# Masking the attention weights straight from PSUM on VectorE, without ScalarE's copy, in an eight-core decoder layer

## The diff under test

The ScalarE step that copies the turned weights (8 heads x 128 columns of bf16) from PSUM to SBUF is gone. Both VectorE multiplies read the PSUM bank instead of the copy, one into each half of `pc_sb`. They wait for the transposes, and for the product of the block before, which reads `pc_sb`. TensorE may write the bank again once the second multiply is done; before, once the copy was.

```diff
@@ program_pe, turned
             m.then_inc(p_t, 1)
-            free[b] = (a_pt, n + 1)
+            free[b] = (d_mk, 2 * n + 2)
@@ program_act
-        def turned(step):
-            n = step[1]
-            act.wait_ge(p_t, n + 1)
-            if n:
-                act.wait_ge(p_pv, n)
-            act.h.activation(pc_sb[:, 1, :, :].rearrange("p h q -> p (h q)"), BANK["t", n].bitcast(BF16),
-                             AF.Copy).then_inc(a_pt, 1)
...
@@ program_dve
         def masked(step):
             n = step[1]
-            dve.wait_ge(a_pt, n + 1)
+            dve.wait_ge(p_t, n + 1)
+            if n:
+                dve.wait_ge(p_pv, n)
+            pt = BANK["t", n].bitcast(BF16).rearrange("p (h q) -> p h q", h=8)
             for kb in range(2):
-                dve.h.tensor_tensor(pc_sb[:, kb, :, :], pc_sb[:, 1, :, :],
-                                    tri_sb[:, 1 - kb, :].unsqueeze(1).to_broadcast([128, 8, 128]),
-                                    ALU.mult).then_inc(d_mk, 1)
+                dve.h.tensor_tensor(pc_sb[:, kb, :, :], pt, tri_sb[:, 1 - kb, :].unsqueeze(1).to_broadcast([128, 8, 128]),
+                                    ALU.mult).then_inc(d_mk, 1)
```

More of the change, by code:

```diff
@@ L292, in build_program @@
     a_q, a_z, a_u, a_lv = [semaphore(n) for n in ("a_q", "a_z", "a_u", "a_lv")]
-    a_lrs, a_ex, a_pt, a_y = [semaphore(n) for n in ("a_lrs", "a_ex", "a_pt", "a_y")]
+    a_lrs, a_ex, a_y = [semaphore(n) for n in ("a_lrs", "a_ex", "a_y")]
     d_con, d_bp, d_ap, d_a, d_dn = [semaphore(n) for n in ("d_con", "d_bp", "d_ap", "d_a", "d_dn")]
@@ L952, in weighted @@
                              AF.Copy).then_inc(a_y, 1)
-        do = {"sq": sq, "rs": rs, "up": up, "k": k, "q": q, "z": z, "u": u, "ln": ln, "X": exps, "T": turned,
-              "PV": weighted}
+        do = {"sq": sq, "rs": rs, "up": up, "k": k, "q": q, "z": z, "u": u, "ln": ln, "X": exps, "PV": weighted}
         act.h.dma_start(out=cvec_sb[:, :], in_=cvec_d).then_inc(c_cvec, 16)
```

## The program it belongs to

```python
def sliding_window_sink_attention(q, k, v, sinks):
    ...
    kw, vw = band(k), band(v)
    scores = jnp.einsum('bnqgrd,bnkgd->bngrqk', qb, kw,
                        preferred_element_type=jnp.float32) * (HEAD_DIM ** -0.5)
    ...
    in_window = (rel >= 0) & (rel < WINDOW)
    ...
    scores = jnp.where(mask, scores, -jnp.inf)
    m = jnp.maximum(jnp.max(scores, axis=-1, keepdims=True), sink)
    p = jnp.exp(scores - m)
    p = p / (jnp.sum(p, axis=-1, keepdims=True) + jnp.exp(sink - m))
    out = jnp.einsum('bngrqk,bnkgd->bnqgrd', p.astype(v.dtype), vw)
    return out.reshape(b, s, ATTN_WIDTH)
```

## Where the time went without the edit

| | |
|---|---|
| time, median of 3 runs | 1217.1 us |
| the profiled execution | 1215.12 us, span 1213.6 us |
| TensorE busy | 1185.8 us (98%) |
| VectorE busy | 535.4 us (44%) |
| ScalarE busy | 428.7 us (35%) |
| GpSimd busy | 189.2 us (16%) |
| mean granted TensorE clock, by core | 0.993 to 0.996 |
| ScalarE's copy of the turned weights (L944) | 16 times, 16.4 us |

### Profiler output for the unedited kernel

How to read it: one execution, slowest core, us unless ns; L and a number is a source line. 1 busy time by engine, 2 the same in 40 slices (tenths; PEclk the granted TensorE clock), 3 DMA queues, 4 the chain that set the end, 5 groups by cost and what they waited for, 6 DMA issues and landing times.

```text
span 1213.6 us, 17823 instructions; the slowest of 8 cores (1212.1 to 1213.6 us)
## 1 busy us (share of the span) xinstructions
PE 1185.8 (98%) x6457; PEld 587.7 (48%) x6457; DVE 535.4 (44%) x915; ACT 428.7 (35%) x567; POOL 189.2 (16%) x216
## 2 busy tenths in 40 slices
PE   6899999999999999999999999999999999999997
PEld 3466666655444444444444444444444444444444
DVE  4422332244337763275743377542667422332235
ACT  3321011123455532457233565324573133102113
POOL 0010000000001431124300024311143000000000
PEclk9999999999999999999999999999999999999999
DMA  8589544443555447745464554478445254855645
GB/s 172 107 140 184 94 67 66 73 69 51 83 78 84 67 65 118 118 64 79 73 97 72 86 75 68 75 107 121 70 63 86 43 84 76 132 82 87 115 79 140
DMA packets 36644, 109.46 MB, mean 90 GB/s; under 512 B 4048, under 2 KB 10704, under 8 KB 36560
## 3 DMA queue, kind: packets, MB, share of 16 engines
q0 software_dynamic: 23504, 90.55, 50.1%
q1 hardware_dynamic: 12912, 17.74, 5.5%
q10 hardware_dynamic: 144, 0.03, 0.0%
HBM read 190.45 MB, written 8.39 MB: 164 GB/s over the span
## 4 chain that ended last, share of the span: by engine, by line
PE 90%; DVE 4%; ACT 2%; issue 2%; DMA 1%; POOL 0%; DVEq 0%; SPq 0%; ACTq 0%; POOLq 0%
PE psf L612 25%; PE psf L616 24%; PE psf L636 23%; PE psm L819 4%; PE psm L730 2%; PE psm L753 2%; PE psm L664 2%; PE psm L742 2%; DVE pc_sb L1091 2%; DMA wf_sb<-wup 1%; DVE hm_sb L984 1%; PE ps_s L767 1%; PE psm L782 1%; PE psm L794 1%; PE psm L715 1%
## 5 line engine op out<-in xcount | busy, mean ns | idle before, releaser
L612 PE MATMUL psf<-h_sb,wf_sb 128*128 128x512 bf16 (+1 forms) x1464 | 324.3, 364 | 1.6 <-DMA wf_sb<-wup 1.6
L616 PE MATMUL psf<-h_sb,wf_sb 128*128 128x512 bf16 (+1 forms) x1464 | 324.1, 364 | 0.0
L636 PE MATMUL psf<-a_sb,wf_sb 128*128 128x512 bf16 (+2 forms) x1606 | 313.5, 353 | 0.1
L1005 DVE TENSOR_TENSOR a_sb<-silu_sb,psf 128x512 bf16<-128x512 bf16 (+1 forms) x198 | 127.1, 643 | 418.9 <-PE psf L616 316.9
L888 ACT ACTIVATE silu_sb<-psf 128x512 bf16<-128x512 f32 (+1 forms) x198 | 110.9, 561 | 339.5 <-PE psf L612 330.6
L636 PEld LDWEIGHTS psf<-a_sb,wf_sb 128*128 128x128 bf16 x1606 | 153.5, 98 | 147.9 <-issue 1.4
L616 PEld LDWEIGHTS psf<-h_sb,wf_sb 128*128 128x128 bf16 x1464 | 143.3, 98 | 150.9
L612 PEld LDWEIGHTS psf<-h_sb,wf_sb 128*128 128x128 bf16 x1464 | 140.3, 98 | 145.7 <-issue 5.1
L1014 DVE SCALAR_TENSOR_TENSOR x_sb<-psf,x_sb 128x512 f32<-128x512 f32 (+2 forms) x152 | 91.2, 605 | 157.3 <-PE psf L636 157.0
L507 POOL DMA_DIRECT2D wf_sb<-wup x84 | 45.4, 541 | 516.6 <-PE psf L616 315.7
L863 ACT ACTIVATE sq_sb<-x_sb 128x2048 bf16<-128x2048 f32 x26 | 49.5, 1905 | 143.1 <-PE psm L664 104.0
(11 more groups left out here) (100 smaller groups left out, 820.0 us busy)
## 6 DMA issues: line engine op xcount, KB each, us to landing
wf_sb<-wup POOLq DMA_DIRECT2D x84, 512.0 KB, 6.0
wf_sb<-wdn POOLq DMA_DIRECT2D x31, 704.0 KB, 7.8
wm_sb<-win POOLq DMA_DIRECT2D x24, 512.0 KB, 7.1
wm_sb<-wout POOLq DMA_DIRECT2D x16, 512.0 KB, 6.6
outT<-x_sb SPq DMA_DIRECT2D x24, 256.0 KB, 3.7
x_sb<-xT SPq DMA_DIRECT2D x2, 2048.0 KB, 19.4
x_sb<-xT SPq DMA_DIRECT2D x8, 384.0 KB, 7.5
wm_sb<-wup POOLq DMA_DIRECT2D x4, 512.0 KB, 9.2
```

What stands on the lines that cost most here:

```text
L612: m = pe.h.matmul(pg[:, 0:n], w[:, 0, d, :], h_sb[:, d, c0:c0 + n], start=d == 0, stop=d == 7)
L616: m = pe.h.matmul(pu[:, 0:n], w[:, 1, d, :], h_sb[:, d, c0:c0 + n], start=d == 0, stop=d == 7)
L636: m = pe.h.matmul(po[:, 0:n], w[:, l, k * 128:(k + 1) * 128], a_sb[:, l, c0:c0 + n], start=l == 0, stop=l == 10)
L1005: dve.h.tensor_tensor(a_sb[:, lf % 11, c0:c0 + n], silu_sb[:, g % 2, 0:n], BANK["up", g][:, 0:n], ALU.mult).then_inc(d_a, 1)
```

## Timing with the edit

The edit hardly moved the run time (-0.15%).

| | before | after |
|---|---|---|
| time, median | 1215.83 us | 1213.82 us |
| ratio to before, 95% interval | | 0.9985 (0.9978 to 0.9991) |
| span of the profiled execution | 1213.6 us | 1211.8 us |
| TensorE busy | 1185.8 us | 1187.1 us (98%) |
| VectorE busy | 535.4 us | 514.1 us (42%) |

Medians of twenty runs each; the ratio leaves out the few slow runs above 1250 us. The kernel became about 0.15% faster, 1.8 us by the ratio (1215.83 x 0.0015; 1.1 to 2.7 us by its interval).

A forecast was written before the change was run, and what follows sets the result against it. The prediction took TensorE, busy 98% of the span, to set the time: 1217.1 us - 1.9 (masked-weight waits gone) + 4.0 (new bank waits) = 1219.2, forecast as 1219 us, 8 times in 10 between 1214.5 and 1225.

The forecast's parts named there:

- The removal of ScalarE's copies gains nothing: ScalarE's 16 copies, 16.4 us of an engine busy 35%, lie off TensorE's path; removing them gains nothing itself.
- The waits for the masked weights go: In the mixer, TensorE's 4 waits for masked weights, 1.9 us in all, should vanish.
- The multiply takes 1.2 us from PSUM: VectorE's mask multiply of 1024 columns from PSUM takes about 1.2 us, a pair 2.4 us everywhere.
- A new wait of 1.0 us at four places for the PSUM bank: At each tile's last block, TensorE's row-norm product waits about 1.0 us for the multiplies' bank: 4 us in all.
- The slower way, multiplies stretched by GpSimd as before: PSUM multiplies beside GpSimd still take 4.62 us a pair; bank wait 3.1 us at four places, about 1230 us total.

## Review

### Why the prediction was wrong

**What happened.** The kernel became 0.15% faster (ratio 0.9985, interval 0.9978 to 0.9991; 1215.83 to 1213.82 us), because TensorE no longer waits at four places for the masked attention weights. Those waits made 1.9 us in its list, and without them its matmuls move forward by 2.6 us at just these four places. In the kernel before, VectorE's mask multiplies read and wrote SBUF, and where they met GpSimd's two norm products they took up to 2.85 us each instead of 0.68, ending about 0.55 us behind the product. Reading the weights from PSUM, they take 678 to 684 ns everywhere. With ScalarE's copies put back but the multiplies reading PSUM, the kernel still gained (ratio 0.998); with the multiplies left in SBUF but GpSimd's two products cut to one column in 128, it gained as much (0.9981). In both, TensorE moved forward at the same four places by the same 2.6 us. So the cause is the meeting of VectorE and GpSimd, and the source in PSUM is what ends it.

**The removal of ScalarE's copies gains nothing: right.** They were 16.4 us of an engine off TensorE's path. Put back, they cost nothing that could be measured: 1214.24 us, against about 1214.8 for the changed kernel on that chip.

**The waits for the masked weights go: right, but they were worth more than the list says.** 1.9 us was forecast and 1.9 us left the list of waits, while TensorE's matmuls moved forward by 2.6 us. The time gained 1.8 us, with an interval of 1.1 to 2.7, which does not tell the two apart.

**The multiply takes 1.2 us from PSUM: wrong, and the step that failed.** The estimate took the slope of VectorE's other PSUM readers, 130 ns for 128 columns. Measured from PSUM: 680 ns for 1024 columns, two columns in the time of one of those readers. They read 4-byte numbers, while the turned weights lie in PSUM as bf16. That the element size makes the difference fits another row of the same kernel: VectorE's product of the SwiGLU half, the same operation with one 4-byte input in PSUM and bf16 for the rest, takes 687 ns for 512 columns. No run changed the element size alone. The kernel's own rows held the better guide: the old multiplies of the same bf16 shape had a median of 686 ns, hidden in a mean of 1373 that the prediction quoted.

The Trainium skill has both answers. Its page "VectorE: DVE Perf Modes", section "The perf-mode tier table", lists a two-tensor operation with any PSUM operand at one element a cycle. The 680 ns disagree with it, being half of the 1.2 us that the slope of the 4-byte readers gives. Its page "Vector Engine (DVE) Microarchitecture Reference", section "5.1 Performance modes — why throughput varies by op and dtype", asks for 2-byte elements in all operands for the packed two-a-cycle mode and not for SBUF; the 680 ns agree.

**A new wait of 1.0 us at four places for the PSUM bank: wrong here, because of the rate alone.** The bank is indeed held until both multiplies are done, and the row-norm product is the next to need it, about 1.5 us after the pair starts. The pair takes 1.28 us, not 2.4. With each multiply made twice, the group took 2.47 us, TensorE waited 4.3 us at exactly four places, and the time rose to 1219.18 us (ratio 1.0023). So the mechanism was right and its term, +4.0 us, had to be about 0. It was a near thing: from the end of the last multiply to TensorE's start 0.26 us pass where TensorE has waited for the bank, a step that the prediction left out, and 1.28 + 0.26 = 1.54 us is just past the 1.5 us, so that the product starts 0.04 to 0.05 us later than before at each of the four places.

With 0 for this term the sum is 1217.1 - 1.9 = 1215.2 us from the time known then, or 1215.83 - 1.9 = 1213.9 us from the median that the later runs gave, against 1213.82 measured. That the last agrees within 0.1 us is in part luck: with TensorE's 2.6 us in place of 1.9 it would be 1213.2, which is as good within the noise. A further part of the miss is the start: 1217.1 was the middle one of three runs (1215.65, 1217.1 and 1354.16), 1.3 us above the median of twenty.

**The slower way, multiplies stretched by GpSimd as before: did not happen.** The longest of the 32 took 684 ns, and pairs that ran beside GpSimd's products took 1.28 us, two times 0.68 with a little overlap. The prediction had reason for that in a PSUM reader that kept its 0.69 us beside such a product.

The Trainium skill's page "SBUF — State Buffer", section "Who interferes with whom", says that a VectorE instruction with two SBUF inputs contends with a GpSimd instruction that reads SBUF, and one with at most one SBUF input, outside the modes that use two ports, does not. The trace agrees on both: two SBUF inputs, up to 2855 ns; one in PSUM and one in SBUF, at most 684.

### What to carry to other kernels

When an instruction's mean is far from its median, look at where the long ones lie before pricing a change to it: here half of the mean was time lost to GpSimd, and it cost TensorE 2.6 us that no count of work shows, 1.9 of them in its list of waits. To price an operation from another place, take rows with the same element size, not only the same engine and memory. And when a reader takes over a PSUM bank, compare its end with the start of the bank's next user, and add the time from the one to the other, 0.26 us here. The pair of 1.28 us was just short enough, and a group of 2.47 us made TensorE wait 1.07 us.

### What was not expected of the hardware

VectorE multiplied bf16 from PSUM by bf16 from SBUF at 680 ns for 128x1024, as fast as with both in SBUF (684 ns with GpSimd's products cut short). With the two inputs in SBUF, a multiply that met a GpSimd product took up to 2855 ns, ending 0.54 to 0.56 us after the product. GpSimd's second product was longer too in that place: 2.62 us, against 2.36 in the changed kernel, where the multiplies are done before it begins.

The list of waits understates what TensorE's waits cost here: the four for the masked weights stand with 1.9 us in the list and moved its matmuls by 2.6, and the four for the bank, with each multiply made twice, stand with 4.3 and moved them by 4.9 (4 x 1.23 to 1.24).
